# Pooling moved from a stage of its own into the input projection, the whole modulation into the first stage, and bias sums of the expert dispatch in half precision

**Profile.** The page is one execution under the profiler, slowest core; times in us unless marked ns, Lnnn a source line. Parts: engine busy times, 40 slices in busy tenths (PEclk is TensorE's granted clock), DMA queues, the critical chain, the costliest instruction groups (busy, mean ns, idle before and its releaser), DMA issues. The chain is left out here.

```text
span 5153.0 us, 99915 instructions
## 1 busy us (share of the span) xinstructions
PE 4546.2 (88%) x39035; PEld 2869.7 (56%) x39036; DVE 2510.1 (49%) x3121; ACT 1919.8 (37%) x2216; POOL 1079.2 (21%) x1071
## 2 busy tenths in 40 slices
PE   4999999966646899869999999999999999999992
PEld 3454545446645666445665566656655555656561
DVE  4010000059866555545544554666456646544555
ACT  5121222135421211224433444555455535434542
POOL 1000000036610000002222222323222222222223
PEclk6999999988856999779999999999999999999996
DMA  4112211133255443245544554767467746544646
GB/s 156 66 72 74 76 69 75 62 96 90 74 171 188 146 139 124 91 181 180 184 135 131 187 181 133 246 223 235 133 201 239 244 152 203 165 133 132 202 134 242
DMA packets 261570, 768.48 MB, mean 149 GB/s; under 512 B 40080, under 2 KB 125392, under 8 KB 207088
## 3 DMA queue, kind: packets, MB, share of 16 engines
q1 hardware_dynamic: 209680, 599.83, 32.9%
q0 software_dynamic: 49088, 156.00, 12.1%
q10 hardware_dynamic: 2592, 9.44, 0.4%
HBM read 628.06 MB, written 137.13 MB: 148 GB/s over the span
## 5 line engine op out<-in xcount | busy, mean ns | idle before, releaser
L2010 PE MATMUL e_pg<-e_w1a_h,e_xT 128*64 128x512 f16 x5088 | 813.6, 391 | 115.9 <-issue 69.2
L2010 PE MATMUL e_po<-e_w2h,e_aT 128*64 128x512 f16 x5088 | 787.7, 380 | 8.9 <-ACT e_aT L1881 8.9
L2010 PE MATMUL e_pg<-e_w1b_h,e_xT 128*64 128x512 f16 x5088 | 786.4, 379 | 4.7 <-DVE e_w1b_l L1940 4.7
L1841 POOL DMA_INDIRECT ffn<-e_out,e_dcur x159 | 323.3, 2033 | 1239.3 <-ACT e_out L1892 1050.5
L2010 PEld LDWEIGHTS e_pg<-e_w1a_h,e_xT 128*64 128x64 f16 x5088 | 344.6, 113 | 351.7 <-issue 155.9
L423 PE MATMUL p_acc<-hT_hi,p_wh 128*128 128x512 f16 (+1 forms) x1440 | 516.3, 359 | 13.7 <-DVE p_wl L386 13.7
L2010 PE MATMUL e_pg<-e_w1a_l,e_xT 128*64 128x512 f16 x2544 | 526.4, 389 | 2.1 <-issue 2.1
L424 PE MATMUL p_acc<-hT_lo,p_wh 128*128 128x512 f16 (+1 forms) x1440 | 516.2, 358 | 0.0
L425 PE MATMUL p_acc<-hT_hi,p_wl 128*128 128x512 f16 (+1 forms) x1440 | 516.1, 358 | 0.0
L2010 PE MATMUL e_pg<-e_w1b_l,e_xT 128*64 128x512 f16 x2544 | 512.8, 379 | 0.0
L2010 PE MATMUL e_po<-e_w2l,e_aT 128*64 128x512 f16 x2544 | 512.2, 380 | 0.0
(11 more groups left out here) (309 smaller groups left out, 7395.0 us busy)
## 6 DMA issues: line engine op xcount, KB each, us to landing
e_raw<-w_gate_up SPq DMA_DIRECT2D x256, 1024.0 KB, 7.4
e_raw<-w_down SPq DMA_DIRECT2D x128, 1024.0 KB, 8.5
proj<-p_ob POOLq DMA_DIRECT2D x36, 1152.0 KB, 4.6
p_raw<-w_in SPq DMA_DIRECT2D x36, 512.0 KB, 4.2
g_sg<-proj SPq DMA_DIRECT2D x9, 2048.0 KB, 11.7
o_w<-w_ada SPq DMA_DIRECT2D x8, 2048.0 KB, 8.6
e_bias<-b_gate_up SPq DMA_DIRECT2D x64, 256.0 KB, 8.8
n_x<-x SPq DMA_DIRECT2D x18, 512.0 KB, 13.8
```

The costliest lines, as they stand in the source:

```text
L1841: pool.indirect_dma_start(ffn_rows, bass.IndirectOffsetOnAxis(ap=dcur[:], axis=0), out[:], None, compute_op=ALU.add).then_inc(out_done, 16)
L2010: mm = nc.tensor.matmul(to[HALF[h]], stationary(q), w(h), start=on, stop=off)
```

**Old kernel.**

| | value |
|---|---|
| time, median of 3 | 5162.1 us (5151.58 to 5163.4) |
| the profiled execution's own time | 5154.72 us |
| its span in the profile | 5153.0 us |
| mean granted TensorE clock | 0.922 |
| TensorE matmul busy | 4546.2 us, 88% |
| VectorE, ScalarE, GpSimd busy | 49%, 37%, 21% |

**Task.**

```python
mod_ctx = silu(c_ctx) @ w_ada + b_ada            # 6 x 1024 values; the same with c for the latent tokens
shift1, scale1, gate1, shift2, scale2, gate2 = split(mod, 6)
h = rms_norm(x, norm1) * (1 + scale1) + shift1
q, f_fwd, f_bwd, iv, og, pu, ga, gb = split(h @ w_in, ...)      # 512 x 6 and 1024 x 2 columns
y_a, s_fin = hgrn2_mixer(q, f_fwd, f_bwd, iv, og, lb, hgrn_norm, s0)
# pool_mixer: group g of 128 channels, window w of (2, 4, 8, 16)
ug2 = ug.reshape(B, rows, GRID_W, 128)
pm = window_mean(window_mean(ug2, w, 1), w, 2)   # context tokens: one mean along the sequence
y_b[g] = ((pm - ug) @ w_pool[g]) * pool_scale
merged = sigmoid(ga) * (y_a @ w_branch_a) + sigmoid(gb) * (y_b @ w_branch_b)
x = x + gate1 * (merged @ w_out)
h2 = rms_norm(x, norm2) * (1 + scale2) + shift2
x = x + gate2 * moe_ffn(h2, ...)                 # top 4 of 32 experts, weighted sum, with the biases b_down
```

**Modification.** The pooling stage is gone. In the projection, the order of the weight blocks is changed: the four pooling blocks alternate with the four `q` blocks at the start. ScalarE puts a pooling block into `sg`, VectorE computes its windows from there (in place, with padded buffers cleared each time) while TensorE goes on with the next blocks, TensorE multiplies by `w_pool` between two blocks into the three free accumulators, and ScalarE and VectorE scale and split the result into float16 halves. The pooling blocks are no longer stored to `proj`.
The front stage computes all 12 chunks of the modulation: 4 ahead of the tiles as before, 8 after the transposes of tiles 1, 3, ..., 15.
The dispatch computes the bias sums as one float16 matmul over 96 rows (high and low halves stacked), has four instead of two buffers for the rows, loads the first expert's eight gate and up chunks and splits four of them. The experts stage begins with those.

```diff
@@ stage_front
+        LOADS = [0, 2, 4, 6, 8, 12, 15] + [NT] * (NC - 6 + 1)
+        LATE = {2 * (n - NB) + 1: n for n in range(NB, NC)}
-                for n in range(NB):
+                for n in range(NC):
                     if n >= 2:
                         sp.wait_ge(ada_r, n - 1)
                     sp.dma_start(w[:, n % 2], w_v[:, :, n * CB:(n + 1) * CB]).then_inc(w_in[n % 2], 16)
-                    load_x(2 * n)
-                    load_x(2 * n + 1)
+                    for t in range(LOADS[n], LOADS[n + 1]):
+                        load_x(t)
+                sp.wait_ge(rows_sb, 1)
+                sp.dma_start(io["mod_rows"], rows[:]).then_inc(rows_out, 16)
+                sp.wait_ge(rows_out, 16)
@@ ScalarE, after tile t's half of h
+                    if t in LATE:
+                        n = LATE[t]
+                        act.wait_ge(ada_r, n + 1)
+                        act.wait_ge(cols_r, n - 1)
+                        nc.scalar.copy(srow[:, n % 2], pm[:, n % 2]).then_inc(srow_r, 1)
                     act.wait_ge(h_r, t + 1)
                     nc.scalar.copy(hi[:, :, bass.ts(t, P)], h[:, u]).then_inc(hi_r, 1)
@@ TensorE, after tile t's transposes
+                    if t in LATE:
+                        n = LATE[t]
+                        if n > NB:
+                            columns(n - 1)
+                        chunk(n)
+                columns(NC - 1)
+                pe.wait_ge(rows_r, 1)
+                nc.tensor.transpose(pr[0:64, 0:P], modr[:].rearrange("p v q k -> p (v q k)"), ident[:]).then_inc(rows_t, 1)
@@ stage_projection, ScalarE
+                for g in range(PAIRS_PU):
+                    split(2 * g + 1, g, 1)
+                    if g:
+                        act.wait_ge(d_r, g)
+                    evacuate(2 * g, 0, "pu", uT)
+                    act.sem_inc(u_r, 1)
+                    split(2 * g + 2, g + 1, 0)
+                    if g:
+                        pooled_high(g - 1)
+                        act.wait_ge(ob_out[1], 16 * g)
+                    evacuate(2 * g + 1, 1, "q", ob[:, 1])
+                    act.sem_inc(ob_ready, 1)
@@ stage_projection, VectorE (windows() is the one of the pooling stage, in place)
+                for g in range(PAIRS_PU):
+                    split(2 * g + 1, 1)
+                    split(2 * g + 2, 0)
+                    if g:
+                        pooled_low(g - 1)
+                    windows(g, WINDOWS[g])
@@ stage_projection, TensorE (one() is a block as before)
+                def pooled(g):
+                    pe.wait_ge(d_r, g + 1)
+                    for n, (t0, tn) in enumerate(GROUPS):
+                        if NG * g + n >= 3:
+                            pe.wait_ge(lo_r, NG * g + n - 2 if n >= 3 else NG * g)
+                        nc.tensor.matmul(acc[:, 5 + n % 3, 0:tn], wp[:, g], d[:, t0:t0 + tn], start=True, stop=True).then_inc(pa_r, 1)
+                for i in range(PAIRS_PU + 1):
+                    one(i, 0)
+                    if i:
+                        pooled(i - 1)
+                    one(i, 1)
+                with pe.Fori(PAIRS_PU + 1, NP) as i:
@@ build
-        with nc.cleanup_on_exit():
-            stage_pooling(nc, io, keep)
@@ stage_dispatch
+                for c in range(4):
+                    sp.dma_start(raw[:, c], io["w_gate_up"][c]).then_inc(raw_in, 16)
@@ ScalarE
+                for c in range(4):
+                    if c == 0:
+                        act.wait_ge(raw_in, 64)
+                    nc.scalar.mul(w1a_h[:, 0, 2 * c:2 * c + 2].rearrange("p k h n -> p (k h n)"), raw[:, c], W_SCALE).then_inc(wh_r, 1)
+                    for t in range(NT * c // 4, NT * (c + 1) // 4):
+                        if t >= BR:
+                            act.wait_ge(brow_out[t % BR], 16 * (t // BR))
+                        for n in range(2):
+                            act.wait_ge(pb_r, 2 * t + n + 1)
+                            nc.scalar.activation(brow[:, t % BR, bass.ts(n, 512)], pb[:, n], ACT.Copy, scale=DESCALE).then_inc(pb_used, 1)
@@ TensorE
-                        nc.tensor.matmul(pb[:, n], wT[:, bass.ts(t, P)], bd[:, bass.ts(n, 512)], start=True, stop=True).then_inc(pb_r, 1)
+                        nc.tensor.matmul(pb[:, n], wT[:, bass.ts(t, P)], bd_hl[:, bass.ts(n, 512)], start=True, stop=True).then_inc(pb_r, 1)
@@ VectorE, in the one-hot loop
+                    if i % 2 and i // 2 < 4:
+                        c = i // 2
+                        dve.wait_ge(wh_r, c + 1)
+                        part = [w[:, 0, 2 * c:2 * c + 2].rearrange("p k h n -> p (k h n)") for w in (w1a_h, w1a_l)]
+                        nc.vector.scalar_tensor_tensor(part[1], raw[:, c], W_SCALE, part[0], ALU.mult, ALU.subtract).then_inc(wl_r, 1)
@@ stage_experts, ScalarE
+                act.sem_inc(wh_ready, 4)
+                split(0, 4, 0)
                 x_T(0)
-                for c in range(CHUNKS):
+                for c in range(5, CHUNKS):
                     split(0, c, 0)
```

More of the change, by code:

```diff
@@ L94, in stage_front @@
         sem = nc.alloc_semaphore
-        NB = 2 * D // CB
+        NB, NC = 2 * D // CB, 6 * D // CB
         w = sb("m_w", [P, 2, KD, CB])
+        n2, modr, rows = sb("m_n2", [P, KD]), sb("m_modr", [P, 2, 4, KD]), sb("m_rows", [64, P])
+        rows_r, rows_t, rows_sb, rows_out = sem("m_rows_r"), sem("m_rows_t"), sem("m_rows_sb"), sem("m_rows_out")
         cc = sb("m_cc", [P, KD, 2])
@@ L235, in _, with chunk @@
                     nc.vector.tensor_tensor(lo[:, :, bass.ts(t, P)], h[:, u], hi[:, :, bass.ts(t, P)], ALU.subtract).then_inc(lo_r, 1)
+                dve.wait_ge(cols_r, NC)
+                for v in range(2):
+                    nc.vector.tensor_tensor(modc[:, v, 2 * KD:], pc[:, 4 * KD:12 * KD].rearrange("p (m v) -> p v m", v=2)[:, v],
+                                            b_ada[:, 2 * KD:], ALU.add)
+                dve.drain()
+                for v in range(2):
+                    m = lambda q: modc[:, v, q * KD:(q + 1) * KD]
+                    nc.vector.tensor_scalar(modr[:, v, 0], m(2), DESCALE, None, ALU.mult)
+                    nc.vector.tensor_scalar(modr[:, v, 2], m(3), X_SCALE, None, ALU.mult)
+                    nc.vector.scalar_tensor_tensor(modr[:, v, 1], m(4), 1.0, n2[:], ALU.add, ALU.mult)
+                    nc.vector.tensor_copy(modr[:, v, 3], m(5))
+                dve.drain()
+                nc.vector.tensor_scalar(modr[:, :, 1], modr[:, :, 1], X_SCALE, None, ALU.mult).then_inc(rows_r, 1)
+                dve.wait_ge(rows_t, 1)
+                nc.vector.tensor_copy(rows[:], pr[0:64, 0:P]).then_inc(rows_sb, 1)
             @block.tensor
             def _(pe):
-                pe.wait_ge(silu_in, 2)
-                for n in range(NB):
+                def chunk(n):
                     pe.wait_ge(w_in[n % 2], 16 * (n // 2) + 16)
@@ L244, in _, with columns @@
                     ada_chunk(nc, pm[:, n % 2], sc32, w[:, n % 2]).then_inc(ada_r, 1)
+                def columns(n):
+                    pe.wait_ge(srow_r, n + 1)
+                    ada_columns(nc, pc[:, 2 * MB * n:2 * MB * (n + 1)], srow[:, n % 2], pick).then_inc(cols_r, 1)
+                pe.wait_ge(silu_in, 2)
+                for n in range(NB):
+                    chunk(n)
                     if n:
[L246 to L249, removed]
+                        columns(n - 1)
+                columns(NB - 1)
                 pe.wait_ge(id_in, 16)
@@ L258, in _ @@
                     mm.then_inc(t_r, 1)
-Q0, F0, OG0, PU0, GATE0, IV0 = 0, 4, 12, 16, 20, 36
+                    if t in LATE:
+                        n = LATE[t]
+                        if n > NB:
+                            columns(n - 1)
+                        chunk(n)
+                columns(NC - 1)
+                pe.wait_ge(rows_r, 1)
+                nc.tensor.transpose(pr[0:64, 0:P], modr[:].rearrange("p v q k -> p (v q k)"), ident[:]).then_inc(rows_t, 1)
+Q0, F0, OG0, GATE0, IV0 = 0, 4, 12, 20, 36
 def stage_projection(nc, io, keep):
+    PAD = max(WINDOWS) // 2
+    CW, RH = GRID_W + 2 * PAD, GRID_H + 2 * PAD
+    PAIRS_PU = len(WINDOWS)
     with ExitStack() as ctx:
@@ L297, in _, with load @@
             def _(sp):
-                with sp.Fori(0, NP) as i:
+                def load(i):
                     for u in range(2):
@@ L302, in _ @@
                         sp.dma_start(raw[:, u], io["w_in"][i * 2 + u]).then_inc(raw_in[u], 16)
+                load(0)
+                for dst, src in ((inv, io["pool_inv"].partition_broadcast(P)), (wp, io["w_pool_l"]), (pscale, io["pool_scale_c"])):
+                    sp.dma_start(dst[:], src).then_inc(pool_in, 16)
+                with sp.Fori(1, NP) as i:
+                    load(i)
                 sp.wait_ge(wl_ready, 2 * NP + 2)
@@ L307, in _, with stored @@
             def _(pool):
+                def pooled(g):
+                    pool.wait_ge(lo_r, NG * g + NG)
+                    for q in range(2):
```

(135 more changed lines are left out.)

305 lines of the change are left out of this document (99 added, 206 removed).

**Estimate beforehand.** The prediction took the stages as running in series, each judged by itself: -151 (pooling) + 17 (front) + 22 (projection) - 22 (dispatch) - 12 (first expert) = -146 us, about 5015 us, between 4988 and 5040 us.

**After the run.** Change in run time: -2.8%.

The changed kernel takes 5010.44 us (median of 4, 5007.09 to 5016.92), the kernel before 5157.53 us (median of 4): a ratio of 0.9718, 95% interval 0.9702 to 0.9733, or 147 us less. The profiled execution took 5010.03 us, with a span of 5008.2 us; the two profiled spans differ by 144.8 us.

A forecast was written before the change was run, and what follows sets the result against it.

The forecast's parts named there:

- the main term: Pooling stage, from its first load to the merge's first load: the whole stage goes, 151 us off the path.
- the bad case: Windows overrun two blocks, 40 us in each of four groups; front stage waits for loads, 80 us; about 5210 us; slower: 0.01.
- The windows are hidden, as forecast: Projection: VectorE's windows, about 35 us for the largest, fit into two blocks of 23.4 us before the next split.
- The projection's term: Projection, TensorE busy throughout: a pooling group's five products take 5.60 us with the accumulator wait, four times, 22 us more.
- The front stage's term: Front stage: some 9 us a pair of tiles, eight pairs 12 us, final rows and store 5 us; 17 us more.
- The dispatch's term: Dispatch: float16 bias products take about 35 us instead of 61.43 us, three VectorE weight splits return 5 us; 22 us less.
- The first expert's term: First expert, four chunks already split and four loaded: its first bias addition comes another 12 us sooner.

**Why the prediction was right, and where its terms were off.**

The prediction was a sum over stages that run in series: the pooling stage's 151 us away, 17 us more in the front stage, 22 us more in the projection, 22 us less in the dispatch, 12 us less at the first expert, 146 us less in all and 5015 us. Measured were 5010.44 us, 147 us less. The sign, the main term and the total were right; the smaller terms missed in both directions. That the total came within 5 us is in part luck: the dispatch gave 13 us less than its term, and the front stage cost 6 us less, the first expert gave 4 us more, and the experts' stretch, which had no term, was 6 us shorter. The forecast's time for the bad case, about 5210 us, is 5217 us by its own terms (160 us and 80 us in place of 22 us and 17 us); nothing hangs on it.

**The main cause is that the pooling stage is gone, and that both of its halves found cheap places.** The stretch from the last store of the scan's output to the merge's first product went from 176.2 to 26.1 us, 150.1 us less. The hosts of the moved work, the front stage and the projection, grew by 10.7 and 24.9 us. That leaves 114.5 us of the 145 us between the two profiles; the dispatch and the first expert gave 24.5 us.

**Neither half would have brought the gain alone.** With only the modulation moved, the kernel took 5159.93 us, 12 us more than the kernel before in the same group of runs (5148.14 us): the pooling stage had VectorE busy for 121 of 146 us and shrank by 5.7 us, less than the front stage grew. With only pooling moved, and the new dispatch kept, it took 5123.63 us, 24.5 us less, and the new dispatch alone is worth 23.6 us of that: eight chunks of modulation with 512 products of two columns held TensorE for 109 us at a granted clock of 0.50. The two chains ran beside each other in the old stage, so the stage's end hung on the longer, and the time fell only once both were out. The prediction took the whole stage off in one term, which was right for the change as a whole, and gave no price for either part by itself. One thing stays open: the second of these kernels kept the modulation in its old, slow form (13.6 us a chunk). Had it stayed in a stage of its own in the new form (3.64 us a chunk at the same clock), its loads would probably have set the length, and pooling alone would have brought something: by estimate 65 us instead of 109 us, from 16 MB and the 256 GB/s that the changed front stage moves. No run shows it.

**The windows are hidden, as forecast.** The step was that the largest windows, about 35 us, fit into the two blocks of 23.4 us before VectorE's next weight split. In the trace the largest took 35.3 us and ended 9.6 us before their products started. Without the windows the projection took 877.6 us, with them 877.2 us. With each computed twice, 103 us more work by the single times, it took 925.6 us: the first half of the added work vanished and the rest appeared, TensorE waiting 40.0 us for three of the groups. So the slack is real and finite: from the start of the largest windows to their products there are 45 us, and the doubled ones of 70.6 us made TensorE wait 25.8 us. The deadline that was missed there is not the one that the forecast named: TensorE waited for the windows' result and not for a weight split. In this order of work the two fall close together, so the forecast lost nothing by it.

**The projection's term, 22 us, was nearly right.** The products of a group, ten instructions with the wait for a third accumulator, interrupt the blocks for 5.55 us in three groups and for 7.05 us in the fourth, which ends at the slower of TensorE's two speeds: 23.7 us of the 24.9 us. The forecast had 5.60 us for each. The other 1.2 us fit the blocks' own products at the slower speed: seven of them behind the fourth group start 0.21 us apart instead of 0.11 us, and the first block stays at the slower speed for 1.1 us longer than before, which costs half of that.

**The front stage's term was too large: 17 us forecast, 10.7 us measured.** The forecast priced a pair of tiles at the slower times, 3.64 us for a chunk and 1.94 us for a tile's transposes: 9 us instead of some 7.5 us, 12 us for eight pairs. From the first tile's transposes to the last tile's it took 71.1 us instead of 63.5 us, so a pair grew by 1 us and not by 1.5 us, and the final rows with their store took 4 us instead of 5 us. These figures are from one profile of each; in the others the start up to the first product of the projection is 129.3 to 132.5 us long with the chunks and 119.4 to 121.9 us without them.

The likely reason is TensorE's pace: with the chunks between the transposes the granted clock of this stretch rose from 0.50 to 0.76, three of the eight chunks took 1.92 us instead of 3.64 us, and most transposes 1.1 us instead of 1.94 us. It isn't shown by itself, since a pair also held waits, in all 7.6 us for VectorE, 5.9 us for the loads of `w_ada` and 4.8 us for ScalarE. What the stage would have taken at the slower clock throughout, no run shows. The Trainium skill says of this clock, on the page "TensorE: Matmul & The Clock Gate", section "What's actually happening", that a clock gate passes only part of the pulses, depending on how busy the engine has been recently; the rise agrees with it, as TensorE was busy for 68% of the stretch instead of 48%.

The front stage is cheap for the modulation also through the form of the product. It holds the two vectors, padded to 32 columns, as the stationary operand in four column tiles and streams 512 columns of weights: 3.64 us for a chunk at a granted clock of 0.50. The old stage loaded every 128 x 128 piece of the weights for two streamed columns: 13.6 us for the same chunk when it ran alone, also at 0.50. The Trainium skill describes this swap with column tiling for a short streamed dimension, on the page "TensorEngine Tiling (Array Packing)", section "When to Use Tiling"; these two times agree with it.

**The dispatch's term was the one that failed: 22 us forecast, 8.7 us measured up to the tables.** The forecast said that the bias products, in float16, would go at ScalarE's pace and end some 26 us sooner. They did go at that pace, 28 us instead of 61 us, which is less than the 35 us that the forecast had for them, but they started 16 us later in the stage, and the forecast had taken their start as unchanged: their operand's low half was split by a VectorE instruction that stood behind the whole chain of positions, and TensorE waited 17.8 us for it. With this one instruction moved ahead of the chain, the dispatch and the first expert's start took 126.3 us instead of 137.1 us, and the time up to the tables was 19 us under that of before, close to the forecast's 22 us. The rest of the miss is VectorE's later one-hot steps: from the last bias product to the tables it took 45.5 us instead of 37.7 us. Three weight splits of 2.28 us each now stand between them, 7 of these 8 us, where the forecast had 5 us.

**The first expert's term was too small: 12 us forecast, 15.8 us measured** from the tables to the first bias addition (34.2 us instead of 50.0 us). With the dispatch and this start alone, the kernel before fell from 5157.99 us to 5134.43 us, 23.6 us less, about the 24.5 us of the two profiles, so this part doesn't depend on the others.

**The remaining 5.8 us in the experts' stretch are within what it varies by from profile to profile.** In seven profiles with the same 159 steps this stretch, from the first bias addition to the combine's first load, lies between 2752.7 us (a kernel with the old dispatch) and 2765.1 us (one with the new one), so nothing shows that they are the change's.

**What to carry to other kernels.**

A stage in which two engines have chains of nearly the same length can be removed only by finding a place for both halves; here either alone gained nothing. Look for the host by engine: here VectorE's windows went under blocks where TensorE was the limit, with the first deadline behind them (their own products, then the weight split that VectorE owes later in its program) as the budget, and TensorE's products went under tiles in which it had waited 30.8 us of 73 for ScalarE.
When one product is made faster, look at where its operands are prepared in the program of each engine. VectorE split the biases when that line of its program came, behind the chain of positions, and that place, not the product, set the start here.
An ablation that changes values can change the amount of work behind it when a router or another data-dependent count follows; compare the stretch, not the total.

**What the runs showed of the hardware that was not expected.**

Work added to TensorE made its other work faster: the transposes of a tile went from 1.94 us to about 1.1 us in most of the front stage, at a mean granted clock of 0.76 instead of 0.50. Eight chunks that would be 29 us of products at the slower pace, with their columns, added only 19 us to TensorE's busy time (54.4 us instead of 35.0 us) and 7 us to the tiles: the other 12 us went into time in which it had been idle.

The same modulation chunk cost TensorE 13.6 us with the weights as the stationary operand and 3.64 us with them streamed, both at a granted clock of 0.50; in the changed front stage some of these chunks took 1.92 us.
